# Products with stationary weights: eight of 512 columns, then eight of 256, in place of one of each in turn

## The chip, the cores and the metric

The kernel runs on one core of a Trainium2 chip. The metric is the device time of one execution in microseconds (us), as the median of the timed runs. TensorE (PE in the profile) multiplies; VectorE (DVE), ScalarE (ACT) and GpSimd (POOL) do the rest; SyncE (SP) issues most of the DMAs.

## The reference

A transformer-like stack on 256 tokens of width 1024, in float32: a first block (feed-forward, token mixing by retention and neighbourhood attention, feed-forward) and a second (a recurrent mixer and a short-convolution mixer). The parts that the change touches are the input products of both feed-forward layers and of the short-convolution mixer:

```python
D_MODEL = 1024; SEQ = 256; D_FF = 2816; WIDTH = 3 * D_MODEL // 2   # 1536

def _swiglu(x, w_in, w_out):
    g, u = jnp.split(x @ w_in, 2, axis=-1)
    return (jax.nn.silu(g) * u) @ w_out

def first_block(x, ...):
    h = _swiglu(_rms_norm(x, ffn1_pre_norm), ffn1_w_in, ffn1_w_out)
    x = x + 0.5 * _rms_norm(h, ffn1_post_norm)
    x = x + _rms_norm(_token_mixing(_rms_norm(x, mix_pre_norm), ...), mix_post_norm)
    h = _swiglu(_rms_norm(x, ffn2_pre_norm), ffn2_w_in, ffn2_w_out)
    return x + 0.5 * _rms_norm(h, ffn2_post_norm)

def shortconv_mixer(h, w_in, conv_w, w_out):
    u = jnp.einsum('bsd,dc->bsc', h, w_in)
    bg = u[..., :WIDTH]
    cg = u[..., WIDTH:2 * WIDTH]
    xv = u[..., 2 * WIDTH:3 * WIDTH]
    gate = u[..., 3 * WIDTH:]
    y = bg * causal_depthwise_conv(cg * xv, conv_w)
    return jnp.einsum('bsc,cd->bsd', y * jax.nn.silu(gate), w_out)

def second_block(x, ...):                  # rmsnorm, recurrent_mixer, then
    x = x + recurrent_mixer(rmsnorm(x, norm_g[0]), ...)
    x = x + shortconv_mixer(rmsnorm(x, norm_g[1]), ...)
    return rmsnorm(x, final_g)
```

## The kernel before

All weights come as one stream of groups of 1 MB (128 partitions x 2048 float32) through a ring of six slots. SyncE issues a group's DMA into `raw`, ScalarE rounds it to `w_hi` (type fp32r, L489), and VectorE writes the rest, `w_lo = raw - w_hi` (L954). The activations are split the same way into a high and a low part. A product of float32 accuracy is then three products in fp32r: high by high, high by low and low by high.

Two forms of product stand in the kernel.

- Straight: 128 tokens are the stationary operand and 512 columns of weights move (`product`, L1565 to L1571, three matmuls of 512 columns).
- Weights stationary: a block of 128 x 128 weights is loaded into PE and the tokens move. `xT[:, k]` holds, for one of the KD = 8 blocks of the contraction, the 256 tokens of the high part and beside them the 256 of the low part. One matmul of 512 columns with the weights `w_hi` makes high by high (columns 0 to 255 of the result) and low by high (256 to 511) at once; one matmul of 256 columns with the weights `w_lo` adds high by low to the columns 0 to 255. ScalarE and VectorE add the two halves of the result afterwards.

In each `x @ w_in` of the feed-forward layers the first 4 groups are straight and the other 18, the chunks, have the weights stationary (`chunk`, L1767). A chunk has two half groups, the gate half and the up half, each 128 columns of `w_in` by 256 tokens, each in a PSUM bank of its own, and each made by 8 products of 512 columns and 8 of 256. In the short-convolution mixer the 20 groups after the first 4 straight ones are built in the same way (`b_pair`, L2024 on). The recurrent mixer (`pair_product`, L1976 on) has the weights stationary too, but all its three matmuls have 256 columns (L1987 to L1989); it isn't changed. Four transposes stand before the first and after the first chunk or pair (`hidden_transposes`, `b_transposes`).

The order on PE is that in which the code is written. Before a chunk PE waits for its group's `w_lo` (`lo_done`) and for the bank to be free. After a half group a signal (`gate_chunk_full`, `chunk_full`, `b_half_full`) on its last matmul releases ScalarE and VectorE, and also the DMA of a later group into the ring slot. Each matmul is preceded by a weight load of its own (LDWEIGHTS, PEld in the profile), also where no load stands in the code.

Of the kernel before, what the change touches and what calls it, by code (L numbers as in the profile page):

```python
# [25 lines left out]
P = 128  # L26
S = 256
T = S // P
DM = 1024
KD = DM // P  # L30
# [17 lines left out]
RING = 6  # L48
# [72 lines left out]
def build(nc, weights, x_in, gains, ident_in, rot_in, colmask_in, dist_in, decay_in, lam_in, bias_in, gate_w_in,  # L121
          gate_b_in, conv_a_in, conv_ab_in, conv_b_in, out):
    with ExitStack() as ctx:
# [3 lines left out]
        def at(name, shape, dt, offset):  # L127
            return nc.alloc_sbuf_tensor_at(name, shape, dt, offset=offset)

        def sb(name, shape, dt=F32):  # L130
            size = 4 * int(np.prod(shape[1:]))
            size += -size % 32
            tensor = at(name, shape, dt, cursor[0])
            cursor[0] += size
            return tensor
# [5 lines left out]
        w_lo = at("w_lo", [P, RING, GROUP], F32R, cursor[0])  # L141
        raw = sb("raw", [P, RING, GROUP])
        w_hi = sb("w_hi", [P, RING, GROUP], F32R)
        xT = sb("xT", [P, KD, 2, S], F32R)
# [1417 lines left out]
        def _(pe):  # L1562
            m = nc.tensor

            def product(dst, hi, lo, k, t, slot, unit, first, last):  # L1565
# [4 lines left out]
                m.matmul(dst, hi[:, k, cols], w_lo[:, slot, w], start=False, stop=False)  # L1570
                return m.matmul(dst, lo[:, k, cols], w_hi[:, slot, w], start=False, stop=last)  # L1571

            def keep_warm(times):

                for _ in range(times):
                    m.matmul(acc[:, 1, 1, 0:256], warm[:, 0:P], warm[:, P:P + 256], start=True, stop=True)

            def opening():
# [15 lines left out]

                pe.wait_ge(warm_set, 1)
                keep_warm(3)
                pe.wait_ge(ident_landed, 16)
                x_transposes(0, 0)
                keep_warm(2)
                x_transposes(1, 0)  # L1600
                first, second = (0, 1), (2, 3)
# [107 lines left out]
            def out_stage(st, hi, lo, chunks, wait_chunk=lambda n: None, after_first=lambda: None, norm=None,  # L1709
                          last=3, free=lambda t: None):  # L1710


                groups = chunks // 2
                blocks = [(0, 1)] + [(n,) for n in range(2, groups - last)] + [tuple(range(groups - last, groups))]
                for block in blocks:
                    for t in range(T):
                        if block[0] == 0:
                            wait_acc_free(pe, t, FIRST_ACC[st])
                            free(t)
                        if st == "b_out" and t == 1 and block[-1] == groups - 1:  # L1720
                            last_by_halves(st, block, hi, lo, chunks)
                            continue
                        for n in block:
                            if t == 0:
                                wait_chunk(n)
                            end = norm if t == 1 and n == groups - 1 else None
                            out_tile(st, n, t, hi, lo, chunks, acc_target, lambda t: (acc_full[t], 1),
                                     (lambda: norm_transposes(norm)(0)) if end else None)
                    if block[0] == 0:
                        after_first()  # L1730

            def first_columns(n, st):

                run = norm_transposes(n)
                g0 = FIRST_GROUP[st]

                def operand(t):
                    return lambda half: wait_operand(FIRST_FILL[f"t{n}"] + 2 * t + half + 1)

                wait_acc_free(pe, 0, FIRST_ACC[st])  # L1740
                column_tile(g0, 0, 0, operand(0))
                column_tile(g0 + 2, 1, 0, lambda half: run(1) if half else None)
                wait_acc_free(pe, 1, FIRST_ACC[st])
                column_tile(g0, 0, 1, operand(1))
                column_tile(g0 + 2, 1, 1)

            def swiglu(which, n):
                st = f"{which}_in"
                g0, c0, f0 = FIRST_GROUP[st], FIRST_ACC[st], FIRST_FILL[st]
                prods0 = ACC_ORDER[:c0].count("V")  # L1750
                n_act = ACC_ORDER[:c0].count("A")
                n_dve = c0 - n_act

                def hidden_transposes(j, par):

                    for t in range(T):
                        pe.wait_ge(acc_free_dve[t], prods0 + 1 + j)
                    pe.wait_ge(bank_free, f0 if isinstance(j, int) and j < 2 else f0 - 1 + j)
                    for c in range(2):
                        for t in range(T):  # L1760
                            i = m.transpose(aux[:, par, c * S + t * P:c * S + (t + 1) * P],
                                            prod[:, par, t, c * P:(c + 1) * P], ident[:])
                    i.then_inc(bank_full, 1)

                c_before = CHUNKS_BEFORE[st]

                def chunk(c):  # L1767

                    pe.wait_ge(lo_done, g0 + STRAIGHT + c + 1)
                    if c < 2:  # L1770
                        pe.wait_ge(acc_free_dve[c], n_dve + 2)
                    else:
                        pe.wait_ge(up_summed, c_before + c - 1)
                    slot = (g0 + STRAIGHT + c) % RING
                    for half in range(2):
                        dst = acc[:, c % 2, half]
                        for k in range(KD):
                            w = slice(2 * P * k + P * half, 2 * P * k + P * (half + 1))
                            m.matmul(dst, w_hi[:, slot, w], xT[:, k].rearrange("p a q -> p (a q)"),  # L1779
                                     start=k == 0, stop=False)  # L1780
                            i = m.matmul(dst[:, 0:S], w_lo[:, slot, w], xT[:, k, 0], start=False, stop=k == KD - 1)  # L1781
                        i.then_inc(chunk_full if half else gate_chunk_full, 1)

                if n == 0:
                    opening()
                else:
                    first_columns(n, st)
                hidden_transposes(0, 0)
                for c in range(CHUNKS):
                    chunk(c)  # L1790
                    if c == 0:
                        hidden_transposes(1, 1)

                def wait_chunk(g):
                    if g < STRAIGHT // 2:
                        pe.wait_ge(bank_free, f0 + g + 1)
                    else:
                        pe.wait_ge(chunk_lo, c_before + 2 * g - STRAIGHT + 2)

                out_stage(f"{which}_out", hT_hi, hT_lo, FF // P, wait_chunk, lambda: None, n + 1, 4,  # L1800
                          lambda t: pe.wait_ge(up_summed, c_before + CHUNKS - 1 + t))
# [223 lines left out]
            def b_pair(n):  # L2025

                g = g0 + B_STRAIGHT + n
                pe.wait_ge(lo_done, g + 1)
                if n < 2:
                    pe.wait_ge(acc_free_dve[n], n_dve + 2)  # L2030
                else:
                    pe.wait_ge(b_summed, n - 1)
                for half in range(2):
                    dst = acc[:, n % 2, half]
                    for k in range(KD):
                        w = slice(2 * P * k + P * half, 2 * P * k + P * (half + 1))
                        m.matmul(dst, w_hi[:, g % RING, w], xT[:, k].rearrange("p a q -> p (a q)"),  # L2037
                                 start=k == 0, stop=False)
                        i = m.matmul(dst[:, 0:S], w_lo[:, g % RING, w], xT[:, k, 0], start=False, stop=k == KD - 1)  # L2039
                    i.then_inc(b_half_full, 1)  # L2040

            first_columns(4, "b_in")
# [1 line left out]
            for n in range(B_PAIRS):  # L2044
                b_pair(n)
                if n == 0:
                    b_transposes(1, 1)
# [107 lines left out]
```

## Time and profile before

| | us |
|---|---|
| median of 3 timed runs | 896.1 (895.62 to 896.21) |
| the profiled execution | 897.02 |
| its span | 895.2 |
| PE busy | 886.6 (99%) |
| PE weight loads (PEld) busy | 755.2 (84%) |
| VectorE busy | 620.0 (69%) |
| ScalarE busy | 486.3 (54%) |

The page sums up one profiled execution. Busy times of one engine are the union of its rows. A matmul's row lasts from its start until its last result is there, so rows of successive matmuls overlap, and the distance from one start to the next says how long a product keeps PE. The timeline gives starts to 0.01 us, so a distance over several products is divided by their number. "PEclk" is the granted clock of TensorE in tenths of the full one.

### The profile page before, as it was taken

To read this page: it belongs to the slowest core of one execution; us is meant where nothing else is said; L and a number is where in the kernel's file an instruction comes from. 1 tells how busy PE (TensorE), PEld (TensorE's weight loads), DVE (VectorE), ACT (ScalarE), POOL (GpSimd) and SP (SyncE) were. 2 spreads that over 40 slices of the span, in tenths; PEclk is the share of its full clock that TensorE was granted. 3 is DMA by queue.
4 is the path that set the end of the run, shared out by engine and by line. 5 is a ranking of instruction groups with operands and counts; after the bars stand their busy time and mean duration, and the time that the engine had idled before them with its cause. 6 is when DMAs were issued, how large, how long until landed. Compare 5 with 4: busy or idle time off the path is not lost.

```text
span 895.2 us, 11411 instructions
## 1 busy us (share of the span) xinstructions
PE 886.6 (99%) x4614; PEld 755.2 (84%) x4614; DVE 620.0 (69%) x791; ACT 486.3 (54%) x649; POOL 64.1 (7%) x87
## 2 busy tenths in 40 slices
PE   8999999999999999999999999999999999999997
PEld 6888888888888888888888888888999888888886
DVE  6787777457866656657677777547879867888872
ACT  6665554444544556526565555435887543555551
POOL 3000000003131100000000000000390000000000
PEclk9999999999999999999999999999999999999999
DMA  9755555557554525554655555546535347555521
GB/s 340 293 189 188 189 187 188 188 189 264 156 207 179 200 95 189 188 187 172 222 176 192 191 190 197 201 153 253 186 127 189 141 171 272 191 189 189 188 94 48
DMA packets 26100, 168.90 MB, mean 189 GB/s; under 512 B 3408, under 2 KB 3584, under 8 KB 6848
## 3 DMA queue, kind: packets, MB, share of 16 engines
q1 hardware_dynamic: 23664, 160.25, 49.7%
q0 software_dynamic: 2240, 7.66, 2.4%
q8 instruction: 37, 0.61, 0.3%
q10 hardware_dynamic: 144, 0.26, 0.1%
q14 instruction: 15, 0.12, 0.0%
HBM read 166.06 MB, written 1.05 MB: 187 GB/s over the span
## 4 chain that ended last, share of the span: by engine, by line
PE 94%; DVE 3%; ACT 1%; issue 1%; DMA 1%; SPq 0%; DVEq 0%; ACTq 0%
PE acc L1569 16%; PE acc L1571 16%; PE acc L1570 16%; PE acc L1779 15%; PE acc L2037 8%; PE acc L1781 8%; PE acc L2039 4%; PE aux L1972 1%; PE acc L1590 1%; PE aux L1704 1%; PE aux L1570 1%; PE aux L1569 1%; PE aux L1571 1%; PE aux L1879 1%; PE acc L1987 1%; PE acc L1988 1%
## 5 line engine op out<-in xcount | busy, mean ns | idle before, releaser
L954 DVE TENSOR_TENSOR w_lo<-raw,w_hi 128x2048 fp32r<-128x2048 f32 x148 | 338.8, 2297 | 95.2 <-ACT w_hi L489 94.7
L489 ACT ACTIVATE w_hi<-raw 128x2048 fp32r<-128x2048 f32 x146 | 277.7, 1911 | 57.8 <-DMA raw<-weights 57.4
L1779 PE MATMUL acc<-xT,w_hi 128*128 128x512 f32 x576 | 202.2, 397 | 0.0
L1781 PE MATMUL acc<-xT,w_lo 128*128 128x256 f32 x576 | 160.7, 279 | 0.0
L1569 PE MATMUL acc<-w_hi,xT 128*128 128x512 f32 x352 | 139.9, 397 | 0.0
L1571 PE MATMUL acc<-w_hi,xT 128*128 128x512 f32 x352 | 137.4, 390 | 0.0
L1570 PE MATMUL acc<-w_lo,xT 128*128 128x512 f32 x352 | 137.1, 389 | 0.0
L1779 PEld LDWEIGHTS acc<-xT,w_hi 128*128 128x128 f32 x576 | 108.1, 188 | 25.9
L2037 PE MATMUL acc<-xT,w_hi 128*128 128x512 f32 x320 | 111.3, 394 | 0.0
L1781 PEld LDWEIGHTS acc<-xT,w_lo 128*128 128x128 f32 x576 | 108.5, 188 | 0.0
L2039 PE MATMUL acc<-xT,w_lo 128*128 128x256 f32 x320 | 88.7, 277 | 0.0
L1571 PEld LDWEIGHTS acc<-w_hi,xT 128*128 128x128 f32 x352 | 66.1, 188 | 14.2
L1569 PEld LDWEIGHTS acc<-w_hi,xT 128*128 128x128 f32 x352 | 66.2, 188 | 13.5 <-issue 0.6
L1570 PEld LDWEIGHTS acc<-w_lo,xT 128*128 128x128 f32 x352 | 66.2, 188 | 12.8
L2037 PEld LDWEIGHTS acc<-xT,w_hi 128*128 128x128 f32 x320 | 60.0, 188 | 13.9
L1569 PE MATMUL acc<-w_hi,hT_hi 128*128 128x512 f32 x176 | 68.7, 390 | 0.0
L1571 PE MATMUL acc<-w_hi,hT_lo 128*128 128x512 f32 x176 | 68.5, 389 | 0.0
L1570 PE MATMUL acc<-w_lo,hT_hi 128*128 128x512 f32 x176 | 68.5, 389 | 0.0
L2039 PEld LDWEIGHTS acc<-xT,w_lo 128*128 128x128 f32 x320 | 60.1, 188 | 0.0
L1571 PEld LDWEIGHTS acc<-w_hi,hT_lo 128*128 128x128 f32 x176 | 33.0, 188 | 6.9
L1569 PEld LDWEIGHTS acc<-w_hi,hT_hi 128*128 128x128 f32 x176 | 33.0, 188 | 6.9
L1570 PEld LDWEIGHTS acc<-w_lo,hT_hi 128*128 128x128 f32 x176 | 33.1, 188 | 6.7
(252 smaller groups left out, 1183.5 us busy)
## 6 DMA issues: line engine op xcount, KB each, us to landing
raw<-weights SPq DMA_DIRECT2D x149, 1024.0 KB, 4.8
gain_pre<-gains POOLq DMA_DIRECT2D x5, 512.0 KB, 4.8
gain_post<-gains POOLq DMA_DIRECT2D x3, 512.0 KB, 4.5
gate_w<-gate_w_in POOLq DMA_DIRECT2D x1, 1536.0 KB, 9.0
x<-x_in SPq DMA_DIRECT2D x4, 256.0 KB, 5.8
raw<-weights SPq DMA_DIRECT2D x2, 512.0 KB, 5.6
bias_raw<-bias_in POOLq DMA_DIRECT2D x16, 64.0 KB, 3.2
nv_b<-nv SPq DMA_DIRECT2D x16, 64.0 KB, 2.5
```

The costliest lines, as they stand in the source:

```text
L489: a.activation(w_hi[:, g % RING], raw[:, g % RING], ACT.Copy).then_inc(hi_done, 1)
L954: v.tensor_tensor(w_lo[:, slot], raw[:, slot], w_hi[:, slot].bitcast(F32), ALU.subtract)\
L1569: m.matmul(dst, hi[:, k, cols], w_hi[:, slot, w], start=first, stop=False)
L1570: m.matmul(dst, hi[:, k, cols], w_lo[:, slot, w], start=False, stop=False)
L1571: return m.matmul(dst, lo[:, k, cols], w_hi[:, slot, w], start=False, stop=last)
L1590: i = m.matmul(acc[:, t, 0], xT[:, k, t * P:(t + 1) * P], w[:, g, unit * UNIT:(unit + 1) * UNIT], start=k == 0 and xT is xT_hi and w is w_ ...
L1704: i = m.transpose(aux[:, 2 * t + h, c * P:(c + 1) * P], tmp[:, t, (4 * h + c) * P:(4 * h + c + 1) * P], ident[:])
L1779: m.matmul(dst, w_hi[:, slot, w], xT[:, k].rearrange("p a q -> p (a q)"), start=k == 0, stop=False)
L1781: i = m.matmul(dst[:, 0:S], w_lo[:, slot, w], xT[:, k, 0], start=False, stop=k == KD - 1)
L1879: i = m.matmul(aux[:, 0, t * RV:(t + 1) * RV], decay[:, h, k, t * P:(t + 1) * P], rv[:, k, h * RV:(h + 1) * RV], start=k == 0, stop=k == T ...
L2037: m.matmul(dst, w_hi[:, g % RING, w], xT[:, k].rearrange("p a q -> p (a q)"), start=k == 0, stop=False)
L2039: i = m.matmul(dst[:, 0:S], w_lo[:, g % RING, w], xT[:, k, 0], start=False, stop=k == KD - 1)
```

## The change

In each half group all eight products with `w_hi` (512 columns) come first and then all eight with `w_lo` (256 columns). Operands, results, waits and signals stay; the sums in columns 0 to 255 are formed in another order. A helper, `w_block`, holds the slice that was written out before.

```diff
+            def w_block(k, half):
+                return slice(2 * P * k + P * half, 2 * P * k + P * (half + 1))
+
...
                     for half in range(2):
                         dst = acc[:, c % 2, half]
                         for k in range(KD):
-                            w = slice(2 * P * k + P * half, 2 * P * k + P * (half + 1))
-                            m.matmul(dst, w_hi[:, slot, w], xT[:, k].rearrange("p a q -> p (a q)"),
+                            m.matmul(dst, w_hi[:, slot, w_block(k, half)], xT[:, k].rearrange("p a q -> p (a q)"),
                                      start=k == 0, stop=False)
-                            i = m.matmul(dst[:, 0:S], w_lo[:, slot, w], xT[:, k, 0], start=False, stop=k == KD - 1)
+                        for k in range(KD):
+                            i = m.matmul(dst[:, 0:S], w_lo[:, slot, w_block(k, half)], xT[:, k, 0], start=False, stop=k == KD - 1)
                         i.then_inc(chunk_full if half else gate_chunk_full, 1)
...
                 for half in range(2):
                     dst = acc[:, n % 2, half]
                     for k in range(KD):
-                        w = slice(2 * P * k + P * half, 2 * P * k + P * (half + 1))
-                        m.matmul(dst, w_hi[:, g % RING, w], xT[:, k].rearrange("p a q -> p (a q)"),
+                        m.matmul(dst, w_hi[:, g % RING, w_block(k, half)], xT[:, k].rearrange("p a q -> p (a q)"),
                                  start=k == 0, stop=False)
-                        i = m.matmul(dst[:, 0:S], w_lo[:, g % RING, w], xT[:, k, 0], start=False, stop=k == KD - 1)
+                    for k in range(KD):
+                        i = m.matmul(dst[:, 0:S], w_lo[:, g % RING, w_block(k, half)], xT[:, k, 0], start=False, stop=k == KD - 1)
                     i.then_inc(b_half_full, 1)
```

PE's queue at the start of the first feed-forward stage's chunks, before (`prod` is a product of the straight part that is transposed, `xT` the tokens, `acc` the PSUM banks):

```order
L1761 MATMUL aux<-ident_gain,prod 128x128 x4
L1779 MATMUL acc<-xT,w_hi 128x512
L1781 MATMUL acc<-xT,w_lo 128x256
L1779 MATMUL acc<-xT,w_hi 128x512
L1781 MATMUL acc<-xT,w_lo 128x256
L1779 MATMUL acc<-xT,w_hi 128x512
```

The same place after; the lines 1779 and 1781 are now 1781 and 1784:

```order
L1764 MATMUL aux<-ident_gain,prod 128x128 x4
L1781 MATMUL acc<-xT,w_hi 128x512 x8
L1784 MATMUL acc<-xT,w_lo 128x256 x8
L1781 MATMUL acc<-xT,w_hi 128x512 x8
L1784 MATMUL acc<-xT,w_lo 128x256 x8
L1764 MATMUL aux<-ident_gain,prod 128x128 x4
```

One chunk has two half groups; in each the products of one kind now stand together, and the transposes after the chunk stand where they stood.

PE's queue at the start of the short-convolution pairs, before:

```order
L2021 MATMUL aux<-ident_gain,b_prod 128x128 x4
L2037 MATMUL acc<-xT,w_hi 128x512
L2039 MATMUL acc<-xT,w_lo 128x256
L2037 MATMUL acc<-xT,w_hi 128x512
L2039 MATMUL acc<-xT,w_lo 128x256
```

The same place after:

```order
L2024 MATMUL aux<-ident_gain,b_prod 128x128 x4
L2039 MATMUL acc<-xT,w_hi 128x512 x8
L2042 MATMUL acc<-xT,w_lo 128x256 x8
L2039 MATMUL acc<-xT,w_hi 128x512 x8
L2042 MATMUL acc<-xT,w_lo 128x256 x8
```

The same move as in the feed-forward stages. The queues of VectorE, ScalarE and SyncE are the same as before.

## Rows read from the trace of the kernel before

**Rows 1.** The page: busy time, granted clock in 40 slices, chain by line.
```profile
PE 886.6 (99%) x4614; PEld 755.2 (84%) x4614; DVE 620.0 (69%) x791; ACT 486.3 (54%) x649; POOL 64.1 (7%) x87
...
PEclk9999999999999999999999999999999999999999
...
PE acc L1569 16%; PE acc L1571 16%; PE acc L1570 16%; PE acc L1779 15%; PE acc L2037 8%; PE acc L1781 8%; PE acc L2039 4%; PE aux L1972 1%; PE acc L1590 1%; PE aux L1704 1%; PE aux L1570 1%; PE aux L1569 1%; PE aux L1571 1%; PE aux L1879 1%
```

**Rows 2.** The waits, PE, whole span: total us, times, longest.
```profile
PE acc L1576 <- DVE warm L1064: 1.3, 1, 1.3
PE acc L1590 <- ACT w_hi L573: 0.5, 1, 0.5
PE acc L1569 <- DVE yT_lo L1379: 0.3, 1, 0.3
PE aux L1583 <- DMA x<-x_in: 0.2, 1, 0.2
```

**Rows 3.** Groups by line and form: count, busy us, mean ns, idle us before.
```profile
L1781 PE MATMUL acc<-xT,w_lo 128*128 128x256 f32 x576 | 160.7, 279 | 0.0
...
L1989 PE MATMUL acc<-xT,w_lo 128*128 128x256 f32 x128 | 36.2, 283 | 0.0
...
L1781 PEld LDWEIGHTS acc<-xT,w_lo 128*128 128x128 f32 x576 | 108.5, 188 | 0.0
...
L1989 PEld LDWEIGHTS acc<-xT,w_lo 128*128 128x128 f32 x128 | 24.5, 192 | 0.0
```

**Rows 4.** Timeline, PE: both feed-forward stages' ends; start us, duration us, instruction.
```profile
32.97 0.48 PE L1779 MATMUL acc<-xT,w_hi 128*128 128x512 f32 x1
...
135.25 0.40 PE L1569 MATMUL acc<-w_hi,hT_hi 128*128 128x512 f32 x1
...
445.19 0.48 PE L1779 MATMUL acc<-xT,w_hi 128*128 128x512 f32 x1
...
545.66 0.39 PE L1569 MATMUL acc<-w_hi,hT_hi 128*128 128x512 f32 x1
```

**Rows 5.** Timeline, PE: alternating pairs in the three stages, 15, 16 and 3.
```profile
59.64 0.40 PE L1779 MATMUL acc<-xT,w_hi 128*128 128x512 f32 x1
...
64.94 0.40 PE L1779 MATMUL acc<-xT,w_hi 128*128 128x512 f32 x1
...
499.90 0.39 PE L1779 MATMUL acc<-xT,w_hi 128*128 128x512 f32 x1
...
505.45 0.39 PE L1779 MATMUL acc<-xT,w_hi 128*128 128x512 f32 x1
...
749.50 0.40 PE L2037 MATMUL acc<-xT,w_hi 128*128 128x512 f32 x1
...
750.56 0.40 PE L2037 MATMUL acc<-xT,w_hi 128*128 128x512 f32 x1
```

**Rows 6.** Timeline, PE: 512-column products alone, first and thirteenth.
```profile
142.12 0.39 PE L1569 MATMUL acc<-w_hi,hT_hi 128*128 128x512 f32 x1
...
144.84 0.39 PE L1569 MATMUL acc<-w_hi,hT_hi 128*128 128x512 f32 x1
```

**Rows 7.** Timeline, PE: 256-column products alone, eight apart.
```profile
653.00 0.28 PE L1988 MATMUL acc<-xT,w_hi 128*128 128x256 f32 x1
...
653.95 0.28 PE L1987 MATMUL acc<-xT,w_hi 128*128 128x256 f32 x1
...
654.91 0.28 PE L1989 MATMUL acc<-xT,w_lo 128*128 128x256 f32 x1
```

**Rows 8.** Timeline, PE: starts of 512-column rows, eight products from each.
```profile
27.39 0.40 PE L1570 MATMUL acc<-w_lo,xT 128*128 128x512 f32 x1
...
29.22 0.39 PE L1569 MATMUL acc<-w_hi,xT 128*128 128x512 f32 x1
...
137.12 0.40 PE L1571 MATMUL acc<-w_hi,hT_lo 128*128 128x512 f32 x1
...
547.50 0.39 PE L1571 MATMUL acc<-w_hi,hT_lo 128*128 128x512 f32 x1
...
856.75 0.39 PE L1569 MATMUL acc<-w_hi,yT_hi 128*128 128x512 f32 x1
...
858.59 0.39 PE L1571 MATMUL acc<-w_hi,yT_lo 128*128 128x512 f32 x1
```

## The prediction

> **What bounds the kernel now.** I read the page first. TensorE (PE) is busy 99% of the span, its granted clock stands at 9 tenths or more in all 40 slices (the upper of its two levels, 2.4 GHz), and four fifths of the chain that ended last are matmul lines [rows 1]. Then the waits of PE: only four in the whole span, together 2.1 us, and none at the lines that change [rows 2]. So in the changed stages nothing else holds PE back, and the time is the number of products times the spacing of their starts. The weights' path (DMA, then ScalarE's w_hi, then VectorE's w_lo) is hidden there; it would matter only if PE became much faster.
>
> Busy time is of no use for the spacing, since matmul rows overlap: the 256-column product has a mean of 279 ns and its weight load one of 188 ns [rows 3], yet 30 such products and loads pass in 5.3 us. What counts is start to start, in the timeline:
> - The stages in question. The 288 product pairs of the first feed-forward stage (FFN) take 135.25 - 32.97 = 102.28 us to the first product of the next stage, the 288 of the second 545.66 - 445.19 = 100.47 us [rows 4]. The instructions are the same, so 1.81 us of the first are a slower rhythm and nothing else.
> - The two rhythms. In FFN 1 fifteen pairs take 64.94 - 59.64 = 5.30 us, 353 ns a pair; in FFN 2 sixteen take 505.45 - 499.90 = 5.55 us, 347 ns a pair. The short-convolution stage starts in the slow one, three pairs in 1.06 us or 353 ns [rows 5]; it stays in it for its first 16 pairs, as FFN 2 does, and then runs at 347 ns.
> - 512 columns alone, settled: twelve products in 144.84 - 142.12 = 2.72 us, 226.7 ns each [rows 6].
> - 256 columns alone, settled: eight in 654.91 - 653.95 = 0.96 us, 120 ns each. These are products of the recurrent mixer with fp32r operands of the same shape as the ones moved here, with a new weight load before each (192 ns in its row against 188) [rows 3, 7].
>
> The settled groups add up to 226.7 + 120.0 = 346.7 ns a pair, which is just the fast alternating rhythm. So grouping has nothing to win over the fast rhythm; it can only remove the slow one.
>
> **The change part by part.**
> It adds and removes no instruction. It only orders PE's queue: in each half group 8 products of 512 columns and then 8 of 256, in place of 8 times one and one. There are 18 chunks x 2 halves in each FFN and 20 x 2 in the other stage: 36 + 36 + 40 = 112 half groups with 896 pairs. Each matmul keeps its own weight load, so the loads stay 16 a half. Waits stand before the first product of a group and the signal on its last product, as now. All consumers (VectorE, ScalarE, the weights' DMA slots) are released at the end of the same 16 products. No queue other than PE's moves.
>
> 1. What goes: the slow rhythm. FFN 1 loses 1.81 us [rows 4]. The first 16 pairs of FFN 2 and of the short convolution lose 353.3 - 346.7 = 6.7 ns each, 32 x 6.7 ns = 0.21 us [rows 5]. Together 2.02 us. This supposes that the new order doesn't have a slow rhythm of its own.
>
> 2. What comes: re-entry of the 512-column groups. A row of 512-column products doesn't start at 226.7 ns. After anything else it needs 2 to 10 products to settle. Eight settled ones would take 1.813 us. The first eight after the alternating pairs take 137.12 - 135.25 = 1.87 us after FFN 1 (+57 ns) and 547.50 - 545.66 = 1.84 us after FFN 2 (+27 ns) [rows 4, 8]. There are 37 starts of such rows from the first at 27.39 us (eight in 1.83 us, +17 ns by rows of two decimals) to the last at 856.75 us (1.84 us, +27 ns) [rows 8]; the others, read the same way, lie between +10 and +60 ns, save two at +80 that hold another disturbance. Their middle is +30 ns. Now this start happens 112 times, each time after eight 256-column products, a passage that the trace before doesn't show. I take the middle: 112 x 30 ns = 3.4 us. Bounds: 0 (the two settled rhythms may fit together without a seam, as their sum suggests) and +57 ns (6.4 us).
>
> 3. Re-entry of the 256-column groups. After another kind of work, the first eight take 653.95 - 653.00 = 0.95 us, against 0.96 settled [rows 7]: -10 ns by the two decimals, of which I take -8. They can't run into waits of the accumulator, since row 7's products also add to the same 256 columns one after the other. 112 x -8 ns = -0.9 us. Bounds: -20 ns (what the two decimals of the rows allow) and 0.
>
> A rule on this. By the Trainium skill, "TensorE: Matmul & The Clock Gate", section "Back-to-back issue gap", a warm matmul follows another after its columns over 2.4 GHz plus about 2.5 ns. By it 512 columns cost 215.8 ns and 256 cost 109.2, in any order, and the change is worth exactly nothing. The trace has 226.7 and 120.0 instead, and two rhythms for one instruction order, so the spacing here depends on what stands around a product.
>
> Sum: -2.02 + 3.4 - 0.9 = about +0.4 us. The profiled execution took 897.02 us (span 895.2 and 1.8 around it), which is 0.9 over the median of the three timed runs, 896.1. The same difference on the median gives 896.5 us. No cover is used up: PE's groups end 0.02 us earlier or later each, and no engine waits or is late by it.
>
> **The rivals.**
> A. The groups lock at once (faster). The case for it is that 226.7 + 120.0 equals the fast rhythm to the nanosecond, so both kinds seem to pay the same 13 ns above their columns, and a passage from one to the other may cost nothing. Against it: 37 of 37 starts of 512-column rows after other work cost something. Then only item 1 remains: 896.1 - 2.0 = 894.1 us.
>
> B. Long re-entry (slower). The place is the first product of each half group after the eight of 256; the price is that of the start after FFN 1, +54 to +57 ns, in which the settling takes ten products, more than the eight that a group has, so that no group ever settles. For it: there, as here, the product ahead was one of 256 columns. Against: after FFN 2 and the short convolution the cost was half of that. It gives 112 x 55 ns - 2.02 = +4.1 us, 900.2 us. It decides from a net excess of (2.02 + 1.8)/112 = 34 ns a half group on.
>
> C. The loads bound the 256 groups (far slower). In the alternation a 256-column product's weights are loaded beside a 512-column product, in a row beside one of 256. If the 188 ns of the load row [rows 3] were the spacing, each half would take 8 x 68 ns more, 112 x 0.54 = +61 us, 957 us. Against: the 120 ns of rows 7 have loads before every product.
> Beside it a page: by the Trainium skill, "TensorE: Matmul & The Clock Gate", section "LDWEIGHTS (loading the stationary operand)", a load takes its 128 columns over 1.2 GHz, 106.7 ns. By that a load just fits beside a 256-column product, which agrees with 120 ns rather than with 188.
>
> D. The new order has two rhythms of its own, the slow one in some stages. The halves of a stage then differ from those of another by a fixed amount, as now; the time falls between A and B, and the chance is in theirs.
>
> **How the numbers follow.** A measurement of this kernel can tell about 0.2%, 1.8 us, from no change. Forecast (net excess of 2 to 34 ns a half, 894.3 to 897.9 us): 0.57. A with less than 2 ns: 0.17, and 0.01 for a gain that I don't see. B: 0.23. C: 0.02. So faster 0.18, same 0.57, slower 0.25. The forecast is the value of the likeliest case, 896.5 us. The range for 8 in 10 takes in most of A and the nearer part of B: 894.2 to 899.4 us.
>
> **What would show it.** Timeline of FFN 1: the settled 256-column starts 0.12 us apart (120 ns; 0.19 would be C). The 512-column starts: 1.84 us for eight if item 2 is right, 1.81 for A, 1.87 for B. A half group 2.79 us long in both FFNs (2.77 for A, 2.83 for B). FFN 1 and FFN 2 equally long from first pair to the next stage, near 101.1 us each, and not 1.8 us apart. PE's waits still only at the start and nothing at the changed lines. The forecast is wrong if the starts of eight 512-column products after 256-column ones don't resemble the starts after other work, or if another stage, unchanged in its instructions, changes its rhythm.

## The result, and the profile after

The changed kernel takes 897.52 us (median of 22 runs, 897.13 to 898.34), the one before 895.76 us (22 runs beside them, 895.09 to 897.74). The ratio is 1.0017, with a 95% interval of 1.0011 to 1.0023: 0.17% slower. That is clear of the noise, less than the 0.2% below which the prediction speaks of no change, and inside the range of 894.2 to 899.4 us. The forecast of 896.5 us was 1.0 us low.

Two things stand in these numbers. The profiled executions differ by only 0.4 us (897.02 and 897.45 us; spans 895.2 and 895.6), while the medians differ by 1.8 us. And the runs of before lie in two clusters: 14 from 895.09 to 896.21 us and 8 from 896.81 to 897.74. The changed kernel has one. The profile of before, 897.02 us, is from the upper one.

The page after, its totals; PE is busy for 0.4 us more than before:

```profile
span 895.6 us, 11411 instructions
...
PE 887.0 (99%) x4614; PEld 757.7 (85%) x4614; DVE 620.0 (69%) x791; ACT 486.4 (54%) x649; POOL 64.2 (7%) x87
```

The waits of PE after, whole span (total us, times, longest). As in [rows 2] all are at the start or before an output stage, and none is at the changed lines, now 1781 and 1784 in the feed-forward stages (FFN) and 2039 and 2042 in the short convolution:

```profile
PE acc L1579 <- DVE warm L1064: 1.3, 1, 1.3
PE acc L1593 <- ACT w_hi L573: 0.5, 1, 0.5
PE acc L1569 <- DVE yT_lo L1379: 0.4, 1, 0.4
PE acc L1593 <- ACT xT L563: 0.3, 1, 0.3
PE aux L1586 <- DMA x<-x_in: 0.2, 1, 0.2
```

The timeline of PE after (start us, duration us, instruction, count): the first product of FFN 1, one of its half groups, whose like instructions the view merges, its end, the first product and the end of FFN 2, and the same of the short convolution. First products and ends answer to [rows 4].

```profile
33.10 0.48 PE L1781 MATMUL acc<-xT,w_hi 128*128 128x512 f32 x1
...
50.40 2.00 PE L1781 MATMUL acc<-xT,w_hi 128*128 128x512 f32 x8
52.24 1.12 PE L1784 MATMUL acc<-xT,w_lo 128*128 128x256 f32 x8
53.20 0.40 PE L1781 MATMUL acc<-xT,w_hi 128*128 128x512 f32 x1
...
134.20 0.40 PE L1569 MATMUL acc<-w_hi,hT_hi 128*128 128x512 f32 x1
...
444.15 0.48 PE L1781 MATMUL acc<-xT,w_hi 128*128 128x512 f32 x1
...
545.25 0.40 PE L1569 MATMUL acc<-w_hi,hT_hi 128*128 128x512 f32 x1
...
744.89 0.48 PE L2039 MATMUL acc<-xT,w_hi 128*128 128x512 f32 x1
...
857.16 0.40 PE L1569 MATMUL acc<-w_hi,yT_hi 128*128 128x512 f32 x1
```

The first product of the short convolution in the trace of before (its end, 856.75, is in [rows 8]):

```profile
745.19 0.48 PE L2037 MATMUL acc<-xT,w_hi 128*128 128x512 f32 x1
```

Eight products of 512 columns take 52.24 - 50.40 = 1.84 us (1.813 settled), eight of 256 columns 53.20 - 52.24 = 0.96 us; the half group takes 2.80 us by these rows. By the stage, FFN 1 takes 134.20 - 33.10 = 101.10 us and FFN 2 545.25 - 444.15 = 101.10 us. Against [rows 4] FFN 1 is 1.18 us shorter (102.28) and FFN 2 0.63 us longer (100.47). The short convolution goes from 111.56 us (745.19 to 856.75 in the trace of before) to 112.27 us (744.89 to 857.16), 0.71 longer. The sum is +0.16 us; the other 0.24 us of the spans' difference lie in unchanged stages.

At the trace's full resolution of 1 ns nearly every half group of the three stages is the same one to 1 ns: its starts are 233, 236, 229, 232, 231, 227, 226, 227 ns apart for 512 columns and 113, 119, 120 (six times) for 256. That is 1841 + 952 = 2793 ns. The alternation of before is a repeating pattern in either rhythm. The fast one repeats after two pairs, 231, 112, 233, 117 ns (693 ns), and the slow one after three, 236, 113, 233, 117, 241, 120 ns (1060 ns). Eight pairs take 2773 ns in the fast one and 2827 ns in the slow one.

### The profile page after: what moved, and what is told of

It is laid out like the page before. It is cut to its first block, busy times and chain, and to the rows that moved or that the text cites. A ratio compares the mean times of both kernels' runs of the same rounds, so it can differ in the third digit from the quotient of the medians.

```text
span 895.6 us, 11411 instructions
## 1 busy us (share of the span) xinstructions
PE 887.0 (99%) x4614; PEld 757.7 (85%) x4614; DVE 620.0 (69%) x791; ACT 486.4 (54%) x649; POOL 64.2 (7%) x87
## 3 DMA queue, kind: packets, MB, share of 16 engines
HBM read 166.06 MB, written 1.05 MB: 187 GB/s over the span
## 4 chain that ended last, share of the span: by engine, by line
PE 94%; DVE 3%; ACT 2%; issue 1%; DMA 1%; SPq 0%; DVEq 0%; ACTq 0%
PE acc L1569 16%; PE acc L1571 16%; PE acc L1570 16%; PE acc L1781 15%; PE acc L2039 8%; PE acc L1784 8%; PE acc L2042 4%; PE aux L1975 1%; PE acc L1593 1%; PE aux L1707 1%; PE aux L1569 1%; PE aux L1571 1%; PE aux L1570 1%; PE aux L1882 1%; PE acc L1991 1%; PE acc L1990 1%
## 5 line engine op out<-in xcount | busy, mean ns | idle before, releaser
L1781 PE MATMUL acc<-xT,w_hi 128*128 128x512 f32 x576 | 144.6, 393 | 0.0
L1781 PEld LDWEIGHTS acc<-xT,w_hi 128*128 128x128 f32 x576 | 103.5, 189 | 18.6
L1784 PEld LDWEIGHTS acc<-xT,w_lo 128*128 128x128 f32 x576 | 78.6, 190 | 5.6
L1784 PE MATMUL acc<-xT,w_lo 128*128 128x256 f32 x576 | 80.3, 282 | 0.0
L2039 PE MATMUL acc<-xT,w_hi 128*128 128x512 f32 x320 | 80.3, 393 | 0.0
L2039 PEld LDWEIGHTS acc<-xT,w_hi 128*128 128x128 f32 x320 | 57.5, 189 | 10.3
L2042 PEld LDWEIGHTS acc<-xT,w_lo 128*128 128x128 f32 x320 | 43.6, 190 | 3.1
L2042 PE MATMUL acc<-xT,w_lo 128*128 128x256 f32 x320 | 44.6, 282 | 0.0
```

Of the source, the lines that this page charges most:

```text
L1781: m.matmul(dst, w_hi[:, slot, w_block(k, half)], xT[:, k].rearrange("p a q -> p (a q)"), start=k == 0, stop=False)
L1784: i = m.matmul(dst[:, 0:S], w_lo[:, slot, w_block(k, half)], xT[:, k, 0], start=False, stop=k == KD - 1)
L2039: m.matmul(dst, w_hi[:, g % RING, w_block(k, half)], xT[:, k].rearrange("p a q -> p (a q)"), start=k == 0, stop=False)
L2042: i = m.matmul(dst[:, 0:S], w_lo[:, g % RING, w_block(k, half)], xT[:, k, 0], start=False, stop=k == KD - 1)
```

## The experiments

The theory after the result had two parts. Each passage from 256-column products back to 512-column ones costs about 20 ns net (the re-entry theory below). And (theory R) FFN 1 of the kernel before has a slow or a fast rhythm by chance, so the 1.81 us that the prediction credited to the change belong to about one execution in four and not to the median. The kernels below have the weights' loads, operands and number of products of the kernel before; only the order of the two kinds differs. All comparisons of time are with the kernel before on the same chip.

### The kernel before, profiled twice more

No edit.

> The kernel before, unchanged, profiled once more. Theory R (rhythm by chance): the alternating stages start in one of two rhythms, 353 or 347 ns a pair, by chance of each execution. Then this profile is either about 897.0 us with one FFN stage 1.8 us longer than the other, or about 895.2 us with both FFN stages near 100.5 us. Theory S (rhythm fixed by the program): FFN 1 takes 102.28 us and FFN 2 100.47 us again, and the time spread of the timed runs has another cause.

> The same once more, for the same two theories. R: in one of the profiles at least, the stage that is slow is another one or none is; the time follows the number of slow stages at 1.8 to 2.1 us each. S: the same as in the first profile, to 0.1 us a stage.

Measured: 895.32 and 895.41 us. The timeline of PE in the first of them (columns as above): first product of FFN 1, fifteen pairs, end.

```profile
32.99 0.48 PE L1779 MATMUL acc<-xT,w_hi 128*128 128x512 f32 x1
...
59.62 0.40 PE L1779 MATMUL acc<-xT,w_hi 128*128 128x512 f32 x1
...
64.82 0.39 PE L1779 MATMUL acc<-xT,w_hi 128*128 128x512 f32 x1
...
133.46 0.39 PE L1569 MATMUL acc<-w_hi,hT_hi 128*128 128x512 f32 x1
```

FFN 1 takes 133.46 - 32.99 = 100.47 us, with pairs at (64.82 - 59.62)/15 = 347 ns where [rows 5] had 353. FFN 2 (100.47 us) and the short convolution (111.56 us) are as in the first profile. In the other profile FFN 1 takes 100.37 us, since there the first chunk is in the fast rhythm too. So the same program can have either rhythm in FFN 1, 1.8 to 1.9 us apart, and the time moves with it: 897.02 against 895.32 and 895.41 us. Theory S, a rhythm fixed by the program, falls. Over all five sets of timed runs of the kernel before, 22 of 81 lie above 896.7 us, and none between 896.21 and 896.81.

### Groups of 4, of 2, and runs of 16

```diff
 # shortened: "512 columns" stands for the matmul with w_hi, "256 columns" for the one with w_lo
 # groups_of_4 (groups_of_2 with 2), in all three stages
-for k in range(KD): 512 columns
-for k in range(KD): 256 columns
+for k0 in range(0, KD, 4):
+    for k in range(k0, k0 + 4): 512 columns
+    for k in range(k0, k0 + 4): 256 columns
 # runs_of_16
-for half in range(2):
-    8 of 512 columns; 8 of 256 columns; signal of the half
+for half in range(2): 8 of 512 columns
+for half in range(2): 8 of 256 columns; signal of the half
```

> Each half group as 4 of 512 columns, 4 of 256, 4 of 512, 4 of 256. Re-entry theory (each passage from 256 to 512 columns costs the first products of a row 233, 236, 229, 232 in place of 226.7 ns, and the first of 256 columns gives 8 ns back): 4 of 512 cost +23 ns, less 8, so +15 ns for each of 224 groups, 3.4 us in place of the changed kernel's 112 x 20 ns = 2.2 us: about 898.7 us, 1.1 us over the changed kernel. Rival (a fixed cost per half group, not per passage): as the changed kernel, 897.5 us. Rival (grouping costs nothing, the difference comes from elsewhere): 895.3 us.

> The 512-column products of both halves of a chunk in a row (16), then the 256-column products of both (16). Re-entry theory: 56 passages in place of 112, each still +20 ns net: 1.1 us, so 896.4 us, 1.1 us under the changed kernel, and each chunk 5.567 us in place of 5.587. Rival (fixed cost per half group): 897.5 us. Against both: the gate half is signalled about 0.9 us later; if a consumer needed it, PE would show waits at the changed lines and the time would be over 898 us.

> Each half group as four times 2 of 512 columns and 2 of 256. Groups of 4 measured 230, 230, 236, 229 and 116, 119, 119, 121 ns: net +13 ns a group. Re-entry theory: cut after two, the 512-column products cost about 230 + 230, +7 ns, and the 256-column ones 116 + 119, -5 ns, so 0 to +7 ns for each of 448 groups: 0 to 3.1 us over the kernel before in its fast rhythm (895.3), so 895.3 to 898.4 us, with the middle at 896.8. Rival (the cost grows with every halving of the groups, as from 16 to 8 to 4): over 899 us.

Measured: groups of 4 898.15 us (ratio 1.0024, 1.0014 to 1.0033), runs of 16 896.58 us (1.0009, 1.0000 to 1.0017), groups of 2 896.44 us (1.0007, 0.9999 to 1.0016). The medians of before beside them were 895.57, 895.57 and 895.39 us.

Timeline of PE in FFN 1, groups of 4:

```profile
60.57 1.08 PE L1782 MATMUL acc<-xT,w_hi 128*128 128x512 f32 x4
61.49 0.64 PE L1785 MATMUL acc<-xT,w_lo 128*128 128x256 f32 x4
61.97 1.08 PE L1782 MATMUL acc<-xT,w_hi 128*128 128x512 f32 x4
```

Timeline of PE in FFN 1, runs of 16:

```profile
61.48 3.82 PE L1780 MATMUL acc<-xT,w_hi 128*128 128x512 f32 x16
65.14 2.08 PE L1784 MATMUL acc<-xT,w_lo 128*128 128x256 f32 x16
67.05 1.32 PE L1780 MATMUL acc<-xT,w_hi 128*128 128x512 f32 x5
```

Four and four take 61.97 - 60.57 = 1.40 us where settled products would take 1.387. Sixteen and sixteen take 67.05 - 61.48 = 5.57 us where settled ones would take 5.547. First product and end of FFN 1 for runs of 16, then for groups of 4, then for groups of 2:

```profile
33.09 0.48 PE L1780 MATMUL acc<-xT,w_hi 128*128 128x512 f32 x1
...
133.85 0.40 PE L1569 MATMUL acc<-w_hi,hT_hi 128*128 128x512 f32 x1
...
33.44 0.48 PE L1782 MATMUL acc<-xT,w_hi 128*128 128x512 f32 x1
...
134.77 0.39 PE L1569 MATMUL acc<-w_hi,hT_hi 128*128 128x512 f32 x1
...
33.06 0.48 PE L1782 MATMUL acc<-xT,w_hi 128*128 128x512 f32 x1
...
133.91 0.40 PE L1569 MATMUL acc<-w_hi,hT_hi 128*128 128x512 f32 x1
```

The stages give the price of a passage with more digits. FFN 1 wholly in the fast rhythm would take 100.36 us (100.47 less 16 pairs at 6.7 ns):

| order in FFN 1 | passages | FFN 1, us | over 100.36 | a passage, ns |
|---|---|---|---|---|
| 16 and 16 | 18 | 100.75 | 0.39 | 22 |
| 8 and 8 (the change) | 36 | 101.10 | 0.74 | 21 |
| 4 and 4 | 72 | 101.33 | 0.97 | 13 |
| 2 and 2 | 144 | 100.85 | 0.49 | 3 |
| alternating, slow | 288 | 102.28 | 1.92 | 7 |

The cost is one of passages and not of half groups: halving them from 36 to 18 halves it. Below 8 a group is cut off before its products have settled, and a passage gets cheaper: in groups of 4 the 512-column products cost 18 ns over settled ones in place of 28, and in groups of 2 about 13. That runs of 16 cost less than groups of 8 also shows that the later signal of the gate half doesn't hold PE up; it has no wait at the changed lines there either. The expectation for groups of 4 was a little high (230, 230, 236, 229 ns were measured for its 512-column products, where 233, 236, 229, 232 had been taken from the changed kernel), and the time with it: 898.15 us for about 898.7.

### Only FFN 1 grouped

```diff
+n_run = KD if which == "f1" else 1       # FFN 2 and short convolution alternate
+for k0 in range(0, KD, n_run): n_run of 512 columns, then n_run of 256
```

> Only the first FFN is grouped 8 and 8; the second and the short convolution alternate as before. Theory R with the chance in FFN 1 alone: FFN 1 takes 101.1 us in every run, 0.65 us over its fast rhythm, and no run lies in the upper cluster: 896.1 us, all runs within 0.7 us of one another. Rival (the other two stages have their own chance of the slow rhythm): the median is near 896.1 too, but some runs lie 1.8 to 2.1 us higher, near 898.

Measured: 896.09 us, eleven runs from 895.80 to 896.58; before beside it 895.39 us, with 4 of 21 runs from 896.92 to 897.19. Its FFN 1, first product and end:

```profile
33.03 0.48 PE L1783 MATMUL acc<-xT,w_hi 128*128 128x512 f32 x1
...
134.13 0.40 PE L1569 MATMUL acc<-w_hi,hT_hi 128*128 128x512 f32 x1
```

FFN 1 takes 101.10 us, FFN 2 100.47 and the short convolution 111.56. So the changed kernel's cost is additive by stage (0.63 here, 0.63 in FFN 2, 0.71 in the short convolution), and with FFN 1 grouped there is no upper cluster. This speaks for the chance being in FFN 1 alone; it rests on eleven runs, of which about three would have been in the upper cluster at 22 in 81.

### Can the fast rhythm be kept? Six kernels that alternate but for a start

The aim was a kernel that always has the fast rhythm and would so beat both.

```diff
 # anchored (anchored_2, anchored_4 with 2, 4): first half of chunks 0 and 1 of each stage
+n_run = KD if c < 2 and half == 0 else 1
 # anchored_lag: the same half groups, 256 columns one step behind
+lag = int(c < 2 and half == 0)      # 512(0) 512(1) 256(0) 512(2) 256(1) ... 256(6) 256(7)
 # first_chunk_8 (first_chunk_2 with 2): chunk 0 of each stage, ahead of the transposes
+n_run = KD if c == 0 else 1
```

> Alternating as before, except for one half group (the first of the first two chunks of each stage), which is grouped 8 and 8. The settled row of 256-column products then always stands ahead of the alternation. If the rhythm depends on the phase in which the alternation is entered, it is now the same in every run: either always fast (FFN stages 100.5 us, 895.3 us, and no upper cluster) or always slow (FFN stages 102.3, short convolution 113.6: about 901 us). Rival (the rhythm is drawn by chance whatever stands ahead): two clusters 1.8 us apart, as in the kernel before, around 895.6 and 897.4.

> As the anchored kernel, but the one half group ahead of the alternation (first half of the first two chunks of each stage) is in groups of 2 in place of 8. Entry theory (the phase in which the alternation is entered sets the rhythm for the rest of the stage): every run alike, each stage either fast (FFN 100.5, short convolution 111.5) or slow (102.2, 113.6). All fast gives 895.2 us with no upper cluster, all slow 900.7. Rival (any break of the alternation other than the transposes ends in the slow rhythm): 900.7 us here too.

> The same with groups of 4 in the one half group. The entry is after 256-column products at 119 and 121 ns in place of the settled 120. Entry theory: alike in every run, fast 895.2 or slow 900.7 us; since the row is nearly settled, slow is the likelier. Rival: the same 900.7.

> The same, but the one half group alternates with the 256-column products one step behind (two of 512 first, two of 256 last), so that the alternation is entered after only two 256-column products in a row. Entry theory: alike in every run, fast 895.2 or slow 900.7 us by the phase. Rival (any break ends slow): 900.7 us. Rival (rhythm by chance): two clusters in one stage or more.

> Only the first chunk of each stage is grouped 8 and 8; the four transposes come after it as before, and from there on the stage alternates. Four kernels that entered the alternation from other products all ran slow; only entries from the transposes have given the fast rhythm. If the transposes do it whatever stood before them: all three stages fast in every run, FFN about 100.4 us each, no upper cluster, 895.2 us (0.1 under the kernel before's lower cluster by the first chunk). If the state ahead of the transposes matters too: one or more stages slow, 897 us (FFN 1 alone) to 900.7 us (all).

> The same with the first chunk in groups of 2, which leaves PE in another phase ahead of the transposes. Same two theories: 895.2 us with no upper cluster if only the transposes count; otherwise a time from 895.2 to 900.7 us in steps of about 1.8 us that may differ from that of the kernel with 8.

Measured, in this order: 900.67, 900.57, 900.95, 900.59, 901.19 and 900.73 us, five runs each; the ratios lie from 1.0047 to 1.0064, and before was between 895.36 and 895.67 us beside them. Timeline of PE in FFN 1, the anchored kernel (anchor of 8): the start and the end of fifteen pairs, and the end of the stage.

```profile
60.01 0.40 PE L1783 MATMUL acc<-xT,w_hi 128*128 128x512 f32 x1
...
65.31 0.40 PE L1783 MATMUL acc<-xT,w_hi 128*128 128x512 f32 x1
...
134.92 0.40 PE L1569 MATMUL acc<-w_hi,hT_hi 128*128 128x512 f32 x1
```

The same for the kernel with 8 and 8 in the first chunk alone, with the stage's first product ahead:

```profile
32.87 0.48 PE L1783 MATMUL acc<-xT,w_hi 128*128 128x512 f32 x1
...
60.20 0.40 PE L1783 MATMUL acc<-xT,w_hi 128*128 128x512 f32 x1
...
65.50 0.40 PE L1783 MATMUL acc<-xT,w_hi 128*128 128x512 f32 x1
...
135.10 0.40 PE L1569 MATMUL acc<-w_hi,hT_hi 128*128 128x512 f32 x1
```

Fifteen pairs take 5.30 us in both: 353 ns, the slow rhythm. In all six profiles all three stages are in it, but for a first chunk told below (FFN 102.2 us, short convolution 113.5). That the entry sets the rhythm fits all of them. The rival of the anchored kernels, that any break of the alternation ends slow, fits the stages as wholes but not the first chunk of the kernel whose 256-column products come one step behind. There the break, two products of 256 columns in a row, is followed by the fast rhythm:

```profile
35.59 0.40 PE L1786 MATMUL acc<-xT,w_lo 128*128 128x256 f32 x2
35.82 0.40 PE L1783 MATMUL acc<-xT,w_hi 128*128 128x512 f32 x1
...
38.25 0.39 PE L1783 MATMUL acc<-xT,w_hi 128*128 128x512 f32 x1
```

Seven pairs take 38.25 - 35.82 = 2.43 us, 347 ns each, and it is so in all three stages. The same break in the second chunk is followed by the slow rhythm, again in all three. So the break alone doesn't decide it.

The hope that the transposes by themselves give the fast rhythm fell with the last two kernels, in which the transposes come right before the alternation and it runs slow all the same. FFN 2 and the short convolution make the comparison: with an alternating first chunk they were fast after it in all four profiles (three of the kernel before, one with only FFN 1 grouped), and with a grouped first chunk, nothing else changed, they were slow in both kernels. What stood ahead of the transposes matters. At the trace's full resolution the three profiles of the kernel before fit that: where the first chunk's slow alternation ended with starts 241 (or 240) and 120 ns apart, the stage ran fast after the transposes (seven of the nine stages); where it ended 235 and 120 ns apart it ran slow (FFN 1 of the first profile). In the ninth (FFN 1 of the last of the three profiles) the first chunk was fast already and the stage stayed so. The chance itself stands further ahead. The work after the last straight product before FFN 1's first chunk started 230 ns after it in the first profile and 233 ns after it in the other two, and in the last the first two transposes started 115 ns apart in place of 108. That these few nanoseconds are the cause was not tested.

In one kernel, groups of 2 in the anchor, two of five runs were at 898.95 and 899.24 us, 1.3 to 2.0 us under the others; none of them was profiled, so it is open whether a stage had the fast rhythm there.

No version beats the kernel before. The nearest, with only FFN 1 grouped, is 0.7 us over its median and has no upper cluster; groups of 2 in all stages are 1.05 us over it. By the stage lengths, FFN 1 in groups of 2 with the other stages alternating would be 101.10 - 100.85 = 0.25 us below the nearest; this is an estimate, and no such kernel was run.

## Why the prediction was right or wrong

The prediction called for no measurable change and a value of 896.5 us. The class and the range held, and so did the price of a half group; one step, item 1, missed for the median. The change on the median was forecast at +0.4 us and measured at +1.76, 1.4 us more. The value came out only 1.0 us low, since the three runs of before that it started from have a median of 896.1 us and the 22 runs one of 895.76; that part is luck.

- **What bounds the stages** held: PE has no wait at the changed lines before or after, and the time follows the spacing of starts. (The four waits of [rows 2] add up to 2.3 us and not 2.1; nothing hangs on it.)
- **Item 1, what goes (-2.02 us)**, failed for the median. For the profiled execution it is nearly right: FFN 1 was 1.81 us longer than FFN 2 by its slow rhythm, and that is gone after. The first 16 pairs of FFN 1 were left out; they are slow as those of FFN 2 are, so 0.11 us more goes, 2.13 in all. But in about three of four executions, by the timed runs, FFN 1 is in the fast rhythm, as in two more profiles. For these only the first chunks' 0.32 us go (48 pairs at 6.7 ns). The prediction then carried the difference of the profiled execution over to the median, although it had noted that this execution was 0.9 us above it. That 0.9 us was the sign: one slow stage.
- **Item 2, re-entry of the 512-column groups (+30 ns)**, was right in kind and nearly in size: 1841 - 1813 = +28 ns a half group, 3.1 us for 112 in place of 3.4.
- **Item 3, the 256-column groups (-8 ns)**, held: 952 - 960 = -8 ns.
- **The sum**: the net excess of a half group was forecast at 22 ns and measured at 20. For the profiled execution the forecast was +0.4 us and the measured difference +0.43 us (897.02 to 897.45). That is partly luck, since the three stages give +0.16 and unchanged ones the rest. With item 1 at -0.32 us the sum is 3.1 - 0.9 - 0.3 = +1.9 us, and stage by stage +0.63 + 0.63 + 0.71 = +1.97. Against the 14 lower runs of before, whose median is 895.62 us, the changed kernel is 1.90 us slower; against all 22 it is 1.76, since the upper cluster's runs lift that median.
- **Rivals.** A (the groups lock at once) is out: eight products of 512 columns take 1.84 us. B (no settling within a group) is out as well: the sixth product is settled. C (bound by the loads) is out at 120 ns. D (two rhythms in the new order) didn't appear: both FFNs take 101.10 us, and 22 runs lie within 1.2 us. The opposite is true: in the 22 runs the change removes the chance, and it makes the typical run slower.
- **The page on the back-to-back gap** (Trainium skill, "TensorE: Matmul & The Clock Gate", section "Back-to-back issue gap") gives a formula, which it calls that of an isolated matmul, that would have made every order equal. The same products took from 100.37 to 102.28 us in FFN 1, by their order and by the rhythm, so the trace decides against carrying it over to this stream, in which a weight load stands before every matmul.

## What to carry to other kernels

A profile is one execution. Before a difference is credited to a change, compare the profiled execution's own time with the spread of the timed runs; if it lies outside that spread (here 897.02 us against 895.62 to 896.21), profile the same kernel again and compare stage by stage. Where stages of identical instructions differ in length within one profile, ask whether the difference belongs to the program or to that execution. And grouping equal matmuls gained nothing here over the usual run: after each change from 256 to 512 columns PE needed five products to settle. Fewer changes (16 and 16) cost less than more (8 and 8, 4 and 4), but groups of 2, which never settle, cost less than 8 and 8 again. The alternation cost least in its fast rhythm and most in its slow one.

## What the runs showed of the hardware that was not expected

- Identical alternating matmuls with fp32r operands (512 and 256 columns, a weight load before each, TensorE at its upper clock level) run in one of two stable rhythms, 347 or 353 ns a pair, for a hundred microseconds at a time. The fast one repeats after two pairs (693 ns), the slow one after three (1060 ns). What stands ahead has a part in the choice: FFN 2 and the short convolution were fast in four profiles and turned slow in both kernels in which only their first chunk was grouped. In the two profiles of the kernel before whose FFN 1 differs by 1.81 us, the starts ahead of the transposes were 235 and 120 ns apart in one and 241 and 120 in the other.
- After another start the slow rhythm is the usual one. In the profiles of the six kernels that alternate so, all 18 stages were slow from the third chunk on; the fast one held for a whole stage only in the kernel before and where FFN 2 and the short convolution were left as there.
- A row of equal 512-column products settles at 226.7 ns and one of 256 at 120.0 ns, each 13.3 ns over its columns at 2.4 GHz. It isn't settled at first: 233, 236, 229, 232, 231 ns came before it in the changed kernel, and 113 and 119 ns before the 120. What in PE or in its reads makes these steps was not isolated and stays open.
